# A RWKV-7 chunk inverse: each matrix and its transpose in a PSUM bank of its own, copied out by two engines

### What does this kernel compute?

```python
def wkv_scan(s0, r, w, k, v, z, b, reverse):
    ...
    def step(S, inp):
        r_t, w_t, k_t, v_t, z_t, b_t = inp
        sz = jnp.einsum('bhvk,bhk->bhv', S, z_t)
        S = S * w_t[:, :, None, :] + sz[..., None] * b_t[:, :, None, :] + v_t[..., None] * k_t[:, :, None, :]
        return S, jnp.einsum('bhvk,bhk->bhv', S, r_t)
    s_fin, ys = lax.scan(step, s0, xs, reverse=reverse)
...
    y_f, s_f = wkv_scan(...)   # forward
    y_b, s_b = wkv_scan(...)   # backward
```

### Which lines change?

At the four levels the two products go to two banks under two names (n2 and m2, n4 and m4, x8 and m8, y1 and m1), and PE signals after each. ACT evicts the first, 256 columns in place of 512, and DVE the second by a plain copy. What waited for one name on PE now waits for both. On DVE, m2 stands ahead of x2, each step's m4 behind its x2 (and ahead of the first `sums`), both m8 behind the second `sums` and ahead of both g1, both m1 ahead of both g2.

```diff
-            for names in ("n2", "akv", "x2 n4", "x4 d8", "x8", "g1", "y1", "g2", "y2", "wp"):
+            for names in ("n2 m2", "akv", "x2 n4 m4", "x4 d8", "x8 m8", "g1", "y1 m1", "g2", "y2", "wp"):
...
-                        b = diagonal("n2", step, four(S.DD), four(S.ND), last=False)
-                        diagonal("n2", step, four(S.ND), four(S.DD), 256, bank=b)
+                        diagonal("n2", step, four(S.DD), four(S.ND))
+                        diagonal("m2", step, four(S.ND), four(S.DD))
...
-                        done(step, "x8")
+                        done(step, "x8", "m8")
                         diagonal("g1", step, four(S.O32), four(S.D2))
...
-                        copy("n2", step, SL[step[2]].S2)
+                        copy("n2", step, SL[step[2]].N2)
...
+                def second(name, step, dst):
+
+                    b = take((name, l, step))
+                    end(v.tensor_copy(dst, b[:, 0:256].rearrange("p (a b) -> p a b", a=4)))
...
+                    for m, step in enumerate(pair):
+                        if n > 0 and not first_of(PAIRS[n - 1][m]):
+                            ve.wait_ge(s_ysum, SECONDS * l + sum(not first_of(x) for x in STEPS[:2 * n - 1 + m]))
+                        second("m2", step, SL[step[2]].D2)
                     for step in pair:
                         S = SL[step[2]]
                         plus("x2", step, S.XB, S.XA)
+                        second("m4", step, S.DD)
                     if then:
                         sums(2 * n + 2)
                     for step in pair:
...
                         plus("d8", step, S.D8, eye)
                     if then:
                         sums(2 * n + 3)
-                    for name in ("g1", "g2"):
+                    for name, other in (("g1", "m8"), ("g2", "m1")):
+                        for step in pair:
+                            S = SL[step[2]]
+                            second(other, step, S.D2 if other == "m8" else S.DD)
                         for step in pair:
                             plus(name, step, SL[step[2]].D8, eye)
```

More of the change, by code:

```diff
@@ L411, in list_groups @@
                     flips(step)
-            for names in ("n2", "akv", "x2 n4", "x4 d8", "x8", "g1", "y1", "g2", "y2", "wp"):
+            for names in ("n2 m2", "akv", "x2 n4 m4", "x4 d8", "x8 m8", "g1", "y1 m1", "g2", "y2", "wp"):
                 for step in pair:
                     for name in names.split():
-                        order.add((name, l, step), "V" if name in ("x2", "x4", "d8", "g1", "g2") else "A")
+                        order.add((name, l, step), "V" if name in ("x2", "x4", "d8", "g1", "g2", "m2", "m4", "m8", "m1") else "A")
             for step in pair:
@@ L1522, in _ @@
                         _, gn, S, _ = slots_of(step)
-                        done(step, "n2")
+                        done(step, "n2", "m2")
                         pe.wait_ge(s_tri, 2 * gn + 2)
                         diagonal("x2", step, four(S.D2), four(S.XA))
-                        b = diagonal("n4", step, four(S.D2), four(S.N2), last=False)
-                        diagonal("n4", step, four(S.N2), four(S.D2), 256, bank=b)
+                        diagonal("n4", step, four(S.D2), four(S.N2))
+                        diagonal("m4", step, four(S.N2), four(S.D2))
                     for step in pair:
                         S = slots_of(step)[2]
-                        done(step, "x2", "n4")
+                        done(step, "x2", "n4", "m4")
                         diagonal("x4", step, four(S.DD), four(S.XB))
@@ L1535, in _ @@
                         done(step, "x4", "d8")
-                        b = diagonal("x8", step, four(S.D8), four(S.XA), last=False)
-                        diagonal("x8", step, four(S.XA), four(S.D8), 256, bank=b)
+                        diagonal("x8", step, four(S.D8), four(S.XA))
+                        diagonal("m8", step, four(S.XA), four(S.D8))
                     for step in pair:
                         S = slots_of(step)[2]
-                        done(step, "x8")
+                        done(step, "x8", "m8")
                         diagonal("g1", step, four(S.O32), four(S.D2))
@@ L1544, in _ @@
                         done(step, "g1")
-                        b = diagonal("y1", step, four(S.D8), four(S.N2), last=False)
-                        diagonal("y1", step, four(S.N2), four(S.D8), 256, bank=b)
+                        diagonal("y1", step, four(S.D8), four(S.N2))
+                        diagonal("m1", step, four(S.N2), four(S.D8))
                     for step in pair:
                         S = slots_of(step)[2]
-                        done(step, "y1")
+                        done(step, "y1", "m1")
                         diagonal("g2", step, four(S.O64), four(S.DD))
@@ L2147, in _ @@
                     for step in pair:
-                        copy("n4", step, SL[step[2]].S1)
+                        copy("n4", step, SL[step[2]].ND)
                     if then:
@@ L2151, in _ @@
                     for step in pair:
-                        copy("x8", step, SL[step[2]].S2)
+                        copy("x8", step, SL[step[2]].N2)
                     if then:
@@ L2155, in _ @@
                     for step in pair:
-                        copy("y1", step, SL[step[2]].S1)
+                        copy("y1", step, SL[step[2]].ND)
                     for step in pair:
```

### Where does the old version spend its time?

The page is one execution under the profiler, slowest core; times in us unless marked ns, Lnnn a source line. Parts: engine busy times, 40 slices in busy tenths (PEclk is TensorE's granted clock), DMA queues, the critical chain, the costliest instruction groups (busy, mean ns, idle before and its releaser), DMA issues.

```text
span 2133.4 us, 49854 instructions
## 1 busy us (share of the span) xinstructions
PE 1991.2 (93%) x21362; PEld 1822.0 (85%) x21362; DVE 1147.7 (54%) x2290; ACT 759.6 (36%) x1326; POOL 358.2 (17%) x413
## 2 busy tenths in 40 slices
PE   4999988889999999999899898889889999999995
PEld 2989687876899999999899778876689999999995
DVE  3202754453767666764501665444566666666664
ACT  3421443421521122122532254331344444444442
POOL 2223315500000000000233225430001011010110
PEclk8999989999999999999999999999889999999998
DMA  9343020000244433442122020000266566666675
GB/s 344 120 145 114 6 80 7 4 3 30 90 158 158 158 104 134 158 158 100 46 80 80 5 81 8 4 4 1 99 230 209 204 225 207 209 214 214 213 231 186
DMA packets 180427, 257.17 MB, mean 121 GB/s; under 512 B 9168, under 2 KB 119200, under 8 KB 180032
## 3 DMA queue, kind: packets, MB, share of 16 engines
q1 hardware_dynamic: 175216, 237.84, 32.0%
q0 software_dynamic: 4992, 16.13, 3.0%
HBM read 239.79 MB, written 16.78 MB: 120 GB/s over the span
## 4 chain that ended last, share of the span: by engine, by line
PE 80%; DVE 9%; issue 3%; DMA 3%; ACT 2%; SPq 1%; DVEq 0%; POOL 0%; ACTq 0%; POOLq 0%
PE bank L1105 56%; PE bank L1433 10%; PE bank L1676 6%; DMA ring<-in_moe_w 2%; PE bank L1422 1%; PE bank L1374 1%; PE bank L1010 1%; PE bank L1052 1%; DVE arena L2821 1%; DVE arena L2765 1%; PE bank L1399 1%; DMA ring<-in_w_in 1%; SPq L902 1%; PE bank L1362 1%; DVE arena L2717 1%
## 5 line engine op out<-in xcount | busy, mean ns | idle before, releaser
L1105 PE MATMUL bank<-g_hi,w_hi 128*128 128x224 f32 (+1 forms) x1376 | 393.5, 286 | 3.7 <-issue 3.6
L1105 PE MATMUL bank<-g_lo,w_hi 128*128 128x224 f32 (+1 forms) x1376 | 391.6, 285 | 0.0
L1105 PE MATMUL bank<-g_hi,w_lo 128*128 128x224 f32 (+1 forms) x1376 | 390.8, 284 | 0.0
L2557 DVE TENSOR_TENSOR w_lo<-ring,w_hi 128x1024 fp32r<-128x1024 f32 x192 | 232.3, 1223 | 131.4 <-ACT w_hi L2233 131.2
L1105 PE MATMUL bank<-proj 128*128 128x320 f32 (+1 forms) x1184 | 282.2, 326 | 17.5 <-DVE proj L2294 17.5
L1433 PE MATMUL bank<-arena 64*64 64x64 f32 (+1 forms) x8640 | 262.3, 226 | 35.7 <-issue 21.2
L1433 PEld LDWEIGHTS bank<-arena 64*64 64x64 f32 x8640 | 246.4, 134 | 50.9 <-issue 27.0
L1105 PEld LDWEIGHTS bank<-g_hi,w_hi 128*128 128x128 f32 x1376 | 264.6, 192 | 5.2 <-issue 4.5
L1105 PEld LDWEIGHTS bank<-g_lo,w_hi 128*128 128x128 f32 x1376 | 264.6, 192 | 0.4
L1105 PEld LDWEIGHTS bank<-g_hi,w_lo 128*128 128x128 f32 x1376 | 264.4, 192 | 0.0
L2233 ACT ACTIVATE w_hi<-ring 128x1024 fp32r<-128x1024 f32 x192 | 201.6, 1057 | 130.3 <-PE bank L1105 107.5
(11 more groups left out here) (311 smaller groups left out, 3000.4 us busy)
## 6 DMA issues: line engine op xcount, KB each, us to landing
ring<-in_moe_w SPq DMA_DIRECT2D x100, 1024.0 KB, 6.9
ring<-in_ffn_w SPq DMA_DIRECT2D x30, 1024.0 KB, 9.2
ring<-in_mod_w SPq DMA_DIRECT2D x28, 1024.0 KB, 6.1
arena<-in_mod_w SPq DMA_DIRECT2D x20, 1024.0 KB, 6.7
ring<-in_w_in SPq DMA_DIRECT2D x20, 1024.0 KB, 8.1
ring<-in_w_out SPq DMA_DIRECT2D x8, 1024.0 KB, 8.3
ring<-in_dft SPq DMA_DIRECT2D x4, 1024.0 KB, 6.7
ring<-in_ffn_w SPq DMA_DIRECT2D x4, 768.0 KB, 6.3
```

What stands on the lines that cost most here:

```text
L1105: ins = mm(out, lhs[x], rhs[y], start=(first and i == 0), stop=(last and i == 2))
L2557: v.tensor_tensor(dst[1], src, f32(dst[0]), ALU.subtract).then_inc(s_lo2, 1)
```

### How fast was the old version?

| what | value |
|---|---|
| time, median of 3 executions | 2141.2 us (2139.48 to 2141.6) |
| the profiled execution's own time | 2135.24 us |
| its span in the profile | 2133.4 us |
| PE busy | 1991.2 us, 93% |
| DVE busy | 1147.7 us, 54% |
| ACT busy | 759.6 us, 36% |
| chain that ended last, PE line 1433 (the 64x64 matmuls of RWKV) | 10% |
| line 1433 first and last seen | 302.3 us and 1438.2 us |
| 1300 to 1350 us: PE, DVE, ACT busy | 42.72, 24.48, 18.46 of 50 us |

### What did the forecast say?

It took PE to set the RWKV stage's pace, with DVE gapless from the first `sums` to g1. 2.4 us a pair over eight pairs gave 19 us, less some 3: 2141.2 + 16 = 2157 us, range 2147 to 2164.

### What happened to the run time?

The edit cost 1.2% of the run time.

The changed kernel takes 2165.13 us (median of four, 2163.26 to 2167.42) beside 2140.34 us before (median of four, 2136.04 to 2141.6): a ratio of 1.0125 with a 95% interval of 1.0106 to 1.0144. The profiled execution took 2163.26 us.

What follows compares the result with a forecast made beforehand.

Steps and rivals of the forecast that it cites:

- PE sets the pace and evictions are mostly hidden, so shorter ones win little: RWKV stage: shorter evictions win 0.2 us at x8 and y1 of each pair, some 4 us in ten pairs.
- m4 of the second step must come ahead of the first `sums`, x4 comes 1.5 us late, x8 on PE 1 us late: DVE before the first `sums`: m4 starts about 1323.15 us, takes 0.42, `sums` 1.6 behind it; x4 starts near 1325.2.
- g1 on PE waits for the second `sums` and a copy; y1 starts 2.6 us late, 2.4 us a pair net: Second `sums` (2.9 us) stands ahead of m8, delaying g1; y1 2.6 us late, less 0.2 to 0.3 won at y1.
- 2.4 us a pair: Net delay at y1 behind the second `sums`, applied to the eight pairs that have `sums`: 19 us.
- Part of it (3 us) comes back, since later gaps of PE shrink when PE stands longer: Later PE gaps named "issue" may shrink when PE stands longer; some 3 us taken off the 19 us.
- the strongest way to end not slower: POOL's `scaled` or state chain behind rh and mt absorbs 2.4 us; about 2138 us. Faster 0.06, same 0.09.
- Only the eight pairs with `sums` pay: Eight of the ten pairs have a next pair and so `sums`; they cost 19 us.

### Why the direction was right and the time came out above the range

The main cause of the slowdown: the change put copies that PE waits for into VectorE's in-order list around the two computations of the next pair's decays (`sums`). VectorE had no slack there: in the second pair of layer 1 it was busy for 6.60 of the 6.88 us from the start of the first `sums` to the end of both g1 evictions, before the change. From the first x2 eviction to the first g1 eviction a pair now takes 10.30 us in place of 7.99. With the copies of just these two levels (m4 and m8) moved to ScalarE, and both banks, both signals and both waits kept at all four levels, the stretch took 8.00 us and the kernel 2135.2 us beside 2136.0 before, a ratio of 1.000 (0.998 to 1.002). So it is the place on VectorE, and not the split, that costs.

In what follows a "stand" is time in which PE waits idle, wp is the product that applies the finished inverse, and rh is the one behind it.

Point by point:

- *PE sets the pace and evictions are mostly hidden, so shorter ones win little.* Right. Where there was something to win, from the first g1 eviction to the first rh eviction, a pair in which the clock held went from 8.17 to 8.05 us: 0.12 us, where 0.2 to 0.3 was forecast.
- *m4 of the second step must come ahead of the first `sums`, x4 comes 1.5 us late, x8 on PE 1 us late.* Right in the pair that it was worked out from, the second of layer 1: x4 came 1.47 us later, and PE stood 0.93 us before x8. As a mean of eight pairs it was slightly less: with m8 back on ScalarE and m4 left on VectorE the stretch took 8.86 us, 0.87 more than before, and the kernel 2141.0 us beside 2136.0.
- *g1 on PE waits for the second `sums` and a copy; y1 starts 2.6 us late, 2.4 us a pair net.* Right at full clock: in that pair g1's eviction came 2.56 us later, and the mean over eight pairs is 2.31 us, or 18.5 us in all. With m4 back on ScalarE and only m8 behind the second `sums`, the stretch took 9.22 us and the kernel 2149.4 us.
- *Part of it (3 us) comes back, since later gaps of PE shrink when PE stands longer.* Half of it came: from the first rh eviction to the next pair's x2 the pairs got shorter by 0.2 us on average, 1.6 us in all. The reason was not borne out: with m4 and m8 on ScalarE, where PE does not stand longer, this part of a pair got shorter by as much (15.84 us in place of 16.08). Single pairs of one kernel differ there by over 1 us, so 0.2 us may be chance. Nor did slack there swallow the 2.4 us, which had been named as the strongest way to end not slower.
- *Only the eight pairs with `sums` pay.* Not quite: the last pair of each layer, which has none, was expected to win a little, and the two together took 1.5 us more. Why was not traced.

The step that failed was "2.4 us a pair" for all eight pairs: it prices PE's stand by its own length alone and puts what the clock does after it at nothing, without a reason. In four of the eight pairs the clock fell to half soon after PE had started again, which cost 4.6 us; without it the time would have been about 2160.5 us (an estimate, 2165.1 less 4.6), inside the forecast range of 2147 to 2164. That the time lies only 1.1 us above the range says little for the sum: 24.8 us were measured where 16 had been worked out. Granted clock (the third value from the end) in a pair of layer 0 of the changed kernel, by microsecond, with busy time of PE, weight load, VectorE, ScalarE and GpSimd:

```profile
318.00:319.00 1.00, 0.00 (x0) 0.00 (x0) 0.93 (x3) 0.00 (x0) 1.00 (x2) 1.00 0.00 0
319.00:320.00 1.00, 0.01 (x1) 0.04 (x2) 1.00 (x3) 0.41 (x1) 0.92 (x2) 1.00 0.00 0
320.00:321.00 1.00, 1.00 (x27) 1.00 (x29) 0.50 (x2) 0.64 (x2) 1.00 (x3) 0.77 0.00 0
321.00:322.00 1.00, 1.00 (x25) 1.00 (x23) 0.57 (x2) 0.00 (x0) 0.92 (x2) 0.50 0.00 0
322.00:323.00 1.00, 1.00 (x25) 1.00 (x23) 0.00 (x0) 0.38 (x1) 0.83 (x3) 0.50 0.00 0
323.00:324.00 1.00, 1.00 (x25) 1.00 (x23) 0.42 (x1) 0.00 (x0) 1.00 (x3) 0.52 0.09 16
324.00:325.00 1.00, 1.00 (x34) 0.88 (x31) 0.41 (x1) 0.38 (x1) 0.92 (x3) 1.00 0.00 0
```

PE does nothing for 2 us and starts g1 at 320. In the microsecond from there the clock falls to 0.50, 1.2 in place of 2.4 GHz, and stays there until 324. The price can be read from PE's timeline of that kernel: the same stretch, from g1 of the first step through wp, in this pair and in one of layer 1, where the clock held:

```profile
319.99 9.19 PE L1433 MATMUL bank<-arena 64*64 64x64 f32 x214 [2.02 <-issue]
...
1352.23 7.92 PE L1433 MATMUL bank<-arena 64*64 64x64 f32 x214 [2.02 <-issue]
```

9.19 us for 214 records against 7.92 for 214: 1.27 us. From the first g1 eviction to the first rh eviction the four pairs with a drop took 9.33 us on average in place of 8.17, 4.6 us in all. In the profile of the kernel before, no pair of this stage has a drop. The Trainium skill ("TensorE: Matmul & The Clock Gate", section "What's actually happening") says of the clock that "the default state is throttled, and activity releases the throttle"; the trace agrees in this pair, the lower clock coming after PE stood 2 us and going again under work. It is not so everywhere: in the 10 us row of the changed kernel below, PE is busy all the time by the profile and has 0.52 of the clock.

The terms make 18.5 - 0.5 + 4.6 - 1.6 + 1.5 = 22.5 us of the 24.8 us measured (the 0.5 is the win behind g1 in the four pairs in which the clock held). The profiled spans differ by more, 27.9 us. Between the two layers' stages the profile of the change is 8.1 us longer than the one before, and there it has a further half-clock stretch, ahead of layer 1's pairs. Granted clock of the changed kernel there, 10 us a row:

```profile
1270.00:1280.00 10.00, 10.00 (x53) 9.78 (x52) 6.77 (x11) 2.63 (x6) 0.00 (x0) 0.52 0.00 0
```

and of the kernel with m4 and m8 on ScalarE (median 2135.2 us; this execution took 2141.9):

```profile
1250.00:1260.00 10.00, 9.40 (x49) 9.28 (x50) 3.76 (x10) 3.13 (x9) 0.00 (x0) 0.57 0.00 0
```

The kernel with only m4 on ScalarE, whose m8 still holds PE up, has none there:

```profile
1260.00:1270.00 10.00, 8.79 (x80) 8.46 (x79) 7.22 (x13) 5.03 (x14) 0.00 (x0) 1.00 0.00 0
```

So that stretch does not go with the copies in VectorE's list. Whether it comes by chance or more often after the split, one profiled execution of each kernel does not show. The 2.3 us between 22.5 and 24.8 were not traced to a place.

### What carries over to other kernels?

Before half of an eviction goes to an engine with a low busy share, look at that engine's list in the very stretch: VectorE was 54% busy over the whole kernel and had no gap where these two copies went; the copies of n2 and y1 stayed on VectorE, and the stretch was back at 8.00 us all the same. An instruction that the pace-setting engine waits for should not stand behind long work that nobody needs yet; and moving it ahead of that work does not help when the work is itself ahead of the next thing waited for (m8 ahead of the second `sums` made the kernel slower still, 2181.6 us). Price a stand of PE with the clock behind it: 2 us of waiting here cost another 1.3 us in half the pairs.

### What did the runs show of the hardware that was not expected?

Length alone did not decide whether the clock fell. Stands of 1.6 to 2.2 us ahead of g1 were followed by a drop in 9 of 16 pairs (the change, and the kernel with only m4 on ScalarE), stands of 3.6 to 3.8 us in 8 of 8, stands of up to 1.1 us in none of the 24 pairs of the three other kernels. One drop followed 1.58 us, while the 2.02 us of the pair of layer 1 above passed without one. What decides between these was not tried.

A long wait that the profile calls `issue` can be a plain semaphore wait. The 2.02 us before g1 are named so, yet they end with the m8 copy, and in the kernel with m8 ahead of the second `sums` they are gone, with a 3.77 us wait for VectorE in their place.

The second `sums` is not of fixed length: 3.1 us on average before and in the change, 4.0 to 4.2 us with m8 ahead of it, when it ran later against other work of GpSimd. Its two 128x128 subtractions took 1.36 us together there in place of 0.56. GpSimd's 128x256 operations beside it took 0.72 to 0.84 us in that run. The Trainium skill ("SBUF — State Buffer", section "Who interferes with whom") says that a VectorE instruction with two SBUF inputs contends with a GpSimd instruction that reads SBUF. The traces fit that: in the change the same subtractions ran beside two 128x128 TENSOR_SCALAR of GpSimd, and there it was those two that took longer, 1.13 us together in place of 0.88. But no run here took GpSimd's work away.
